# Spacing of Fourier row and column work among the attention items of an encoder block on eight cores

**Profile.** How to read it: one execution, slowest core, us unless ns; L and a number is a source line. 1 busy time by engine, 2 the same in 40 slices (tenths; PEclk the granted TensorE clock), 3 DMA queues, 4 the chain that set the end, 5 groups by cost and what they waited for, 6 DMA issues and landing times.

```text
span 1067.7 us, 17173 instructions; the slowest of 8 cores (1054.1 to 1067.7 us)
## 1 busy us (share of the span) xinstructions
PE 970.5 (91%) x6032; PEld 484.6 (45%) x6032; DVE 474.5 (44%) x854; ACT 399.0 (37%) x648; POOL 212.2 (20%) x166
## 2 busy tenths in 40 slices
PE   2269998799978879999999999999999999999998
PEld 1124444455545644444444544444444444444443
DVE  1136746566556652222225663434343434343433
ACT  3156886566746652222226751111111111111110
POOL 3004224000100013443324453010601070000000
PEclk9979999989989689999999999999999999999999
DMA  9996826658695583110109973050403130000113
GB/s 185 179 165 120 188 72 100 119 112 176 121 158 149 153 143 63 40 40 20 40 1 238 295 142 115 1 79 2 158 1 55 25 119 1 1 1 20 68 71 158
DMA packets 61347, 103.90 MB, mean 97 GB/s; under 512 B 4304, under 2 KB 40272, under 8 KB 61264
## 3 DMA queue, kind: packets, MB, share of 16 engines
q0 software_dynamic: 31856, 32.25, 22.6%
q1 hardware_dynamic: 29408, 70.56, 20.6%
HBM read 122.45 MB, written 12.58 MB: 126 GB/s over the span
## 4 chain that ended last, share of the span: by engine, by line
PE 79%; DMA 8%; ACT 5%; DVE 3%; issue 3%; POOL 0%; another core or an unknown queue 0%; SPq 0%; DVEq 0%; ACTq 0%; POOLq 0%
PE ps_all L661 21%; PE ps_all L645 21%; PE ps_all L550 11%; DMA arena<-x 4%; PE ps_all L509 4%; PE ps_all L429 4%; PE ps_all L623 4%; DMA arena<-w_ada 3%; PE ps_all L595 3%; PE ps_all L592 3%; ACT arena L743 2%; PE ps_all L433 2%; PE ps_all L470 2%; PE ps_all L571 1%; PE ps_all L534 1%
## 5 line engine op out<-in xcount | busy, mean ns | idle before, releaser
L645 PE MATMUL ps_all<-arena 128*128 128x512 bf16 x1024 | 223.6, 379 | 0.0
L661 PE MATMUL ps_all<-arena 128*128 128x512 bf16 x1024 | 223.5, 379 | 0.0
L813 ACT ACTIVATE arena<-ps_all 128x512 f32<-128x512 f32 x128 | 76.4, 598 | 336.0 <-PE ps_all L645 334.3
L661 PEld LDWEIGHTS ps_all<-arena 128*128 128x128 bf16 x1024 | 100.4, 98 | 120.7
L645 PEld LDWEIGHTS ps_all<-arena 128*128 128x128 bf16 x1024 | 100.0, 98 | 120.5
L1059 DVE SCALAR_TENSOR_TENSOR arena<-ps_all,arena 128x512 bf16<-128x512 f32 x128 | 88.4, 691 | 140.0 <-ACT arena L813 140.0
L1075 DVE TENSOR_TENSOR arena<-ps_all,arena 128x512 f32<-128x512 f32 x128 | 88.5, 691 | 121.4 <-PE ps_all L661 121.4
L550 PE MATMUL ps_all<-arena 128*128 128x512 bf16 x512 | 118.1, 384 | 0.0
L1159 POOL TENSOR_TENSOR arena<-arena 128x1024 bf16<-128x1024 f32 x32 | 75.3, 2362 | 115.7 <-PE ps_all L661 73.4
L743 ACT ACTIVATE arena<-ps_all 128x1280 bf16<-128x1280 f32 (+1 forms) x64 | 77.5, 1211 | 52.7 <-PE ps_all L470 47.0
L429 PE MATMUL ps_all<-arena 128*128 128x512 bf16 (+1 forms) x288 | 69.7, 388 | 17.0 <-DMA arena<-w_in 14.0
(11 more groups left out here) (110 smaller groups left out, 1002.3 us busy)
## 6 DMA issues: line engine op xcount, KB each, us to landing
arena<-x SPq DMA_DIRECT2D x50, 512.0 KB, 7.5
arena<-w SPq DMA_DIRECT2D x32, 512.0 KB, 3.6
arena<-w_ada POOLq DMA_DIRECT2D x12, 1024.0 KB, 13.7
arena<-w POOLq DMA_DIRECT2D x32, 256.0 KB, 10.0
out<-arena SPq DMA_DIRECT2D x16, 512.0 KB, 2.6
arena<-w_in POOLq DMA_DIRECT2D x14, 512.0 KB, 27.4
scr_rows<-arena SPq DMA_DIRECT2D x32, 128.0 KB, 3.4
arena<-scr_rows SPq DMA_DIRECT2D x16, 256.0 KB, 2.8
```

Source lines behind the costliest of these rows:

```text
L645: ins = e.matmul(bank(n % 4), lhsT=W1q[qt % 2][:, kc, fc * 128:(fc + 1) * 128], rhs=h2T[:, kc, tb * 512:(tb + 1) * 512], start=(kc == 0), ...
L661: ins = e.matmul(bank(4 + n % 4), lhsT=aTq[i % 2][:, fc, tl * 128:(tl + 1) * 128], rhs=W2q[qt % 2][:, fc, hc], start=(fc == 0), stop=(fc = ...
L813: e.activation(out=sqf[n % 2], in_=bank(n % 4), func=AF.Square).then_inc(s_sqf)
```

**Old kernel.**

| | before |
|---|---|
| time, median of 3 runs | 1067.27 us (1066.24 to 1068.77) |
| the profiled execution | time 1069.31 us, span 1067.7 us, core 3; other cores 1054.1 to 1066.3 us |
| TensorE matmul busy | 970.5 us, 91% |
| VectorE, ScalarE, GpSimd busy | 474.5 us, 399.0 us, 212.2 us |
| HBM read, written | 122.45 MB, 12.58 MB |

**Computes.**

```python
h = _rmsnorm(x, norm1_w[l]) * (1.0 + scale1) + shift1
z = h @ w_in[l] + b_in[l]
q, k, v, u, g_a, g_b = jnp.split(z, split_pts, axis=-1)
...
y_na = _neighbourhood_attention(q, k, v, rpb[l]) @ w_na_out[l]   # 8 heads, 8 x 16 window on a 64 x 64 grid
y_fn = _fourier_mix(u) @ w_fn_out[l] + b_fn_out[l]               # Re(2-D DFT over positions, 128 channels), 4 groups
merged = jax.nn.sigmoid(g_a) * y_na + jax.nn.sigmoid(g_b) * y_fn
x = x + gate1 * (merged @ w_o[l])
h2 = _rmsnorm(x, norm2_w[l]) * (1.0 + scale2) + shift2
x = x + gate2 * (jnp.square(jax.nn.relu(h2 @ w_mlp_in[l])) @ w_mlp_out[l])
```

**Patch.** The distance between the column pairs falls from 11 to 10 items. Within a pair the second column's V steps start at offsets 6 and 8 in place of 7 and 9, its X steps at 10 and 11 in place of 11 and 12, and the second T is at 9 in place of 10. The first Z is at item 93 in place of 102, and the 33 Z steps are spread over 35 items in place of 26. The F steps, three items apart, begin at item 64 in place of 73. The steps m, the queue program and all arithmetic stay.

```diff
     for M in range(8):
-        b = 2 + 11 * M
+        b = 2 + 10 * M
         if M < 6:
             fill[b + 1].append(("S", 22 + 2 * M))
             fill[b + 4].append(("S", 23 + 2 * M))
             fill[b + 6].append(("L", 11 + M))
             fill[b + 7].append(("D", 11 + M))
-        for t, h, at in ((0, 0, 1), (0, 1, 3), (1, 0, 7), (1, 1, 9)):
+        for t, h, at in ((0, 0, 1), (0, 1, 3), (1, 0, 6), (1, 1, 8)):
             fill[b + at].append(("V", M, t, h, 0))
             fill[b + at + 1].append(("V", M, t, h, 1))
-        for t, e, at in ((0, 0, 6), (0, 1, 7), (1, 0, 11), (1, 1, 12)):
+        for t, e, at in ((0, 0, 6), (0, 1, 7), (1, 0, 10), (1, 1, 11)):
             fill[b + at].insert(0, ("X", M, t, e))
         if M < 7:
             fill[b + 5].append(("T", M + 1, 0))
-            fill[b + 10].append(("T", M + 1, 1))
+            fill[b + 9].append(("T", M + 1, 1))
     for i in range(6):
         fill[8 + 10 * i].append(("m", 2 + i))
     for i, k1 in enumerate(ZORD):
-        fill[102 + 26 * i // 33].append(("Z", k1))
+        fill[93 + 35 * i // 33].append(("Z", k1))
     for r in range(8):
-        fill[73 + 3 * r].append(("F", r))
+        fill[64 + 3 * r].append(("F", r))
     return fill
```

**Outcome.** Run time went up by 2.5%.

The changed kernel is slower: 1095.96 us in the median against 1068.02 us, a ratio of 1.0246 with a 95% interval of 1.0222 to 1.0269, or some 26 us; differences are taken by the ratios throughout. One of the four runs of the changed kernel, 1242.03 us with four cores at a lower granted clock, is left out of the ratio. The time is outside the predicted range (1061 to 1083 us). The profiled execution has a span of 1092.0 us on core 4.

A forecast was written before the change was run, and what follows sets the result against it. TensorE was taken to bound the attention items during the column pairs, the scores-and-exp loop those without filler. TensorE and Z terms left +1.3 us, F +4 and +2, x +1: +8, partly hidden, so +5: 1072 us, range 1061 to 1083.

The forecast's parts named there:

- the x tiles have four items in place of five to land: +1 us: Loads of x for the next column pair: one item less to land in was put at +1 us.
- The step on F: F steps: the first and third stand one item behind the X their weight loads follow, +4 and +2 us.
- The sum for TensorE: Attention items: pairs -6.5 us, longer Z part +8.9, one item less without filler -1.1, leaving +1.3 us.
- Some of the sum will be hidden: Whole kernel: some of the summed +8 us would not show in the time, leaving +5 us.
- The named way to the other side: Pairs: loads land in time in a less crowded queue, TensorE's part shrinks 9 us, 1061 us; chance of faster 0.30.

**Why the prediction was wrong.**

The prediction was 1072 us, slower by 5 us, and slower was its likeliest outcome; the time rose by 26 us (ratio 1.0246), to 1095.96 us. The direction was right, and the reasons given for it make up the smaller part of the loss.

**The main cause** is that the x tiles for the next column pair come too late for ScalarE, in every pair. On the slowest core ScalarE's wait for x in the attention items rose from 6.6 to 23.4 us, 16.8 of the 25.8 us by which the waits for loads grew; the other 9.0 us are VectorE's wait for the Fourier weight. With the two x loads issued ahead of the store in SyncE's queue, and nothing else touched, the wait for x was gone and the changed kernel took 1073.14 us (1.0036), some 22 us less; this also takes away what the kernel before had waited. Two things had to come together:

- *Fewer items to land in.* Four items in place of five lie between the row step whose store precedes the loads and the square that reads x. From the issue of the loads to ScalarE's arrival at the square were 6.0 to 8.6 us with five items and 3.8 to 5.1 us with four (from the second pair on, over the kernels before and after and four variants that leave the x loads behind the store).
- *A load that takes longer.* The adaLN steps (m) come every ten items, and now the pairs do too, so from the second pair on a 1 MB load is issued 2.4 to 3.4 us ahead of x. x landed after 9.1 to 9.7 us; before, with 6.3 to 8.4 us between the issues, after 5.3 to 7.5 us.

ScalarE stood still for the difference, 3.7 to 5.2 us in each of these pairs and 6.5 us in the first. Each of the two alone makes a small part of the wait. Over the eight cores it was 1.4 to 6.6 us in the kernel before, 5.7 to 13.0 us in the changed kernel with the adaLN steps moved out of step (1079.41 us, 1.0104), 4.4 to 13.1 us in the changed kernel with the square one item later, still in step (1091.19 us, 1.0190), and 17.1 to 27.8 us with both. In the kernel before with the adaLN steps put in step by their items, though the loads met less closely, it was 2.9 to 10.7 us, and the time 1071.8 us (1.0021). Why the kernel with the later square is some 9 us slower than the one out of step, with nearly the same waits for loads (21.5 and 19.6 us in the mean of the cores), is open.

**The step that failed** is the term "the x tiles have four items in place of five to land: +1 us". On the slowest core it measured 16.8 us of added wait, and putting x early gave back 22 us. The term counted one lost item and put nothing for a longer landing time. It didn't ask what else would be in flight at the new place, though the diff shows it: the list of the steps m keeps its period of ten while the pairs take on the same. The trace before held the price too: in its first pair the adaLN load was issued 2.1 us ahead of x, x landed after 12.6 us, and ScalarE had its one long wait for x there:

```profile
210.82 1.06 ACT L679 ACTIVATE arena<-arena 128x1024 bf16<-128x1024 f32 x1 [5.25 <-DMA arena<-x]
```

**The step on F was right in its mechanism.** F folds the Fourier output weight, which is loaded behind a row step's store. The step said that the first and third F, moved to one item behind the row step that their weight loads follow, would add 4 and 2 us. VectorE's wait for the weight pieces rose from 3.8 to 12.8 us (9.7 for the first, 3.1 for the third), 9.0 us in place of 6, and with F three items later the time fell by 0.6%, some 6 us, to 1088.37 us. The wait was then still 6.6 us; the weight also took longer to land (10.0 us for the first piece, 8.1 us in the kernel before), and why is open.

**The sum for TensorE was about right.** It said -6.5 us for the pairs, and +7.8 us for nine more items with column steps (the Z part) and one fewer without filler. The row that it took for the first column step, 355.38 us, is about an item late, for the first such matmul starts at 353.60 us; the difference hardly changes by it. With x early and F three items later, the pairs ended 6.0 us sooner than in the kernel before, and the rest up to the merge took 52.0 us in place of 45.3, +6.7 us. This kernel waits as long for loads as the one before (10.3 us, all for F, against 6.6 for x and 3.8 for F), so the two may be compared. It took 1066.84 us, a ratio of 0.9960 (0.9942 to 0.9978); the few us below the kernel before were not taken apart further.

**"Some of the sum will be hidden" was mostly wrong.** It took +8 us down to +5; of the waits that came, little was hidden. The waits for loads on ScalarE and VectorE together, in the profiled slowest core, against the time:

| kernel | wait for x, us | wait for F weights, us | sum | time over the kernel before, by the ratio, us |
|---|---|---|---|---|
| before | 6.6 | 3.8 | 10.4 | 0 |
| changed | 23.4 | 12.8 | 36.2 | +26 |
| changed, adaLN steps out of step | 7.6 | 13.7 | 21.3 | +11 |
| changed, x loads ahead of the store | 0 | 13.7 | 13.7 | +4 |
| changed, F three items later | 25.4 | 6.6 | 32.0 | +20 |
| changed, square one item later | 13.1 | 14.2 | 27.3 | +20 |
| changed, x ahead and F later | 0 | 10.3 | 10.3 | -4 |
| before, adaLN steps in step | 4.9 | 2.0 | 6.9 | +2 |

From before to changed the waits grow by 25.8 us and the time by 26 us. The other lines follow within some 6 us; each is one profiled core. In the mean over the eight cores the waits grow by 29.1 us and the spans by 25.6 us, so some 3.5 us of 29 were hidden. ScalarE and VectorE look idle enough, at 37% and 44% of the span, but a wait inside their order of steps holds up exp or the bias product, and TensorE stands still behind them: it was busy 19.26 of 20 us in the middle of the pairs before and 13.76 after.

**The named way to the other side** (the loads land in time because the queue is less crowded, 1061 us) was wrong in its conclusion: the DMA engines were less busy (share 0.59 in place of 0.81 between 260 and 280 us), and x still landed later. What counted was the one load beside it: with only that load's step moved, x landed after 5.1 to 6.7 us.

**What to carry to other kernels.**

When a schedule's period changes, write down every other period in it (here the adaLN steps every ten items) and look which transfers will now be issued together in every round; read what such a meeting costs from a round of the old trace where it already happens. Count the slack of a prefetch in us from its issue to the arrival of the engine that reads it, and compare it with the landing time in that company; the median landing over a whole kernel says little. In an in-order queue, loads that no store has to precede belong ahead of the store that waits for a result.

**What the runs showed of the hardware that was not expected.**

How long two 512 KB loads of x on SyncE's queue take to land followed how far behind a 1 MB load on GpSimd's queue they were issued. On the slowest core of the six kernels with the x loads behind the store, from the second pair on: issued 2.0 to 2.4 us behind it they landed after 8.8 to 10.4 us, 2.9 to 4.2 us behind after 7.6 to 9.9 us, 4.7 to 5.8 us behind after 6.4 to 8.0 us, 6.3 to 8.4 us behind after 5.3 to 7.5 us, 9.3 and 10.8 us behind after 5.2 and 5.1 us. How the DMA engines share out the packets of the two queues was not looked into.
